# The end of a hybrid encoder step: one more accumulating transfer, stores moved to SyncE's queue, means taken a tile ahead

**Profiler page.** One profiled execution on the slowest core, in us unless ns is written; L12 is line 12 of the kernel. 1 busy time (PEld: TensorE's weight loads), 2 busy tenths in 40 slices (PEclk: granted clock), 3 DMA queues, 4 the chain that ended last, 5 costly groups with the idle time before them and its releaser, 6 DMA issues.

```text
span 620.6 us, 8564 instructions
## 1 busy us (share of the span) xinstructions
PE 535.6 (86%) x3138; PEld 294.8 (48%) x3138; DVE 276.0 (44%) x790; ACT 171.8 (28%) x447; POOL 106.1 (17%) x145
## 2 busy tenths in 40 slices
PE   1999999989999998889999999962989999999600
PEld 1786775536777774334555555541323333333100
DVE  1601365666675754534456555328314343222204
ACT  5302244232323222123344333110111221221203
POOL 4000002323241412100000000002712212112111
PEclk9999999999999999989999999975899999999955
DMA  7852105003003003072553011877298999997457
GB/s 250 294 177 84 52 8 197 0 2 135 1 1 136 2 3 136 19 238 93 179 202 146 35 69 51 338 272 250 50 353 258 343 368 353 335 347 272 69 102 262
DMA packets 63968, 100.56 MB, mean 162 GB/s; under 512 B 10333, under 2 KB 43280, under 8 KB 63894
## 3 DMA queue, kind: packets, MB, share of 16 engines
q1 hardware_dynamic: 53306, 76.43, 35.5%
q0 software_dynamic: 4464, 13.39, 9.1%
q10 hardware_dynamic: 6156, 10.19, 4.5%
HBM read 85.53 MB, written 17.61 MB: 166 GB/s over the span
## 4 chain that ended last, share of the span: by engine, by line
PE 46%; DMA 5%; issue 5%; DVE 3%; POOL 2%; ACT 1%; ACTq 1%; SPq 0%; POOLq 0%; DVEq 0%
PE bank L929 11%; PE bank L831 9%; PE bank L950 6%; PE bank L564 5%; PE bank L776 2%; PE bank L795 2%; PE bank L759 2%; PE bank L913 2%; PE bank L853 1%; DMA weight_ring<-x_rows 1%; PE bank L815 1%; DMA slot_tokens<-token_and_weight,router_index 1%; POOL slot_tokens L1268 1%; DMA x_rows<-expert_y,rows_to_add 1%; DMA x_rows<-gate_up,rows_to_add 1%
## 5 line engine op out<-in xcount | busy, mean ns | idle before, releaser
L929 PE MATMUL bank<-weight_ring,expert_xT 128*32 128x512 f32 x336 | 79.3, 599 | 0.0
L929 PE MATMUL bank<-gate_up,expert_xT 128*32 128x512 f32 x432 | 72.2, 606 | 1.3 <-ACT expert_xT L1550 0.6
L552 PE MATMUL bank<-hT,weight_ring 128*128 128x288 f32 x256 | 69.9, 410 | 0.0
L831 PE MATMUL bank<-weight_ring,mixT 128*128 128x512 f32 x128 | 60.0, 602 | 0.0
L552 PEld LDWEIGHTS bank<-hT,weight_ring 128*128 128x128 f32 x256 | 47.0, 190 | 10.9 <-issue 0.5
L1167 POOL TENSOR_TENSOR small<-small 128x1 f32<-128x1 f32 (+5 forms) x25 | 16.7, 674 | 207.5 <-DVE small L1621 207.5
L469 PE MATMUL bank<-hT,weight_ring 128*128 128x288 f32 x192 | 47.6, 408 | 1.1 <-ACT gla_v L1345 0.7
L950 PE MATMUL bank<-down,expert_hiddenT 128*32 128x512 f32 x288 | 43.6, 595 | 0.9 <-ACT expert_hiddenT L1546 0.9
L469 PEld LDWEIGHTS bank<-hT,weight_ring 128*128 128x128 f32 x192 | 36.2, 190 | 11.8 <-issue 1.5
L564 PE MATMUL bank<-weight_ring,hT 128*128 128x512 f32 (+1 forms) x80 | 40.8, 630 | 0.0
L539 PE MATMUL bank<-weight_ring,hT 128*128 128x512 f32 (+1 forms) x80 | 38.5, 598 | 0.0
(11 more groups left out here) (327 smaller groups left out, 840.0 us busy)
## 6 DMA issues: line engine op xcount, KB each, us to landing
down<-in_exp_w_down SPq DMA_DIRECT2D x12, 1024.0 KB, 13.5
weight_ring<-in_w_in SPq DMA_DIRECT2D x5, 2048.0 KB, 8.4
gate_up<-in_exp_w_gate SPq DMA_DIRECT2D x18, 512.0 KB, 9.3
gate_up<-in_exp_w_up SPq DMA_DIRECT2D x18, 512.0 KB, 10.7
weight_ring<-in_exp_w_gate SPq DMA_DIRECT2D x14, 512.0 KB, 8.3
weight_ring<-in_exp_w_up SPq DMA_DIRECT2D x14, 512.0 KB, 9.8
weight_ring<-in_w_out SPq DMA_DIRECT2D x2, 2048.0 KB, 8.5
down_ring<-in_exp_w_down SPq DMA_DIRECT2D x4, 1024.0 KB, 8.8
```

Source lines behind the costliest of these rows:

```text
L552: last = mm(o[:, 0:HALF], w[:, k, j * P:(j + 1) * P], hT[:, k, half], start=(k == 0), stop=(k == KD - 1))
L831: last = mm(bank[3][0:ROWS[i], 0:512], mixT[:, k, T0[i]:T0[i] + ROWS[i]], ring(G_WO0 + hf, 512)[:, k, :], start=(k == 0), stop=(k == KD - 1))
L929: last = mm(o[t, :], xgT[:, q % 2, k, t], w[:, k], start=(k == 0), stop=(k == KD - 1))
```

**Timings so far.**

| what | value |
|---|---|
| median of 3 runs | 619.94 us (618.9 to 621.99) |
| profiled execution, its own time | 622.17 us |
| its span, first to last instruction | 620.6 us |
| busy in the span: PE, DVE, ACT, POOL | 535.6, 276.0, 171.8, 106.1 us |
| transfers | 100.56 MB, 162 GB/s on average |

**Reference program.**

```python
xp = xp + mo                                        # residual after the mixers
xp = xp + hier_moe(rms_norm(xp, norm2_w[i]), *moe_w)  # 16 experts, 2 per token
...
y_prompt = rms_norm(xp, final_norm_w)               # the same for xs, y_sample

def rms_norm(x, w):
    y = xf * lax.rsqrt(jnp.mean(xf * xf, axis=-1, keepdims=True) + EPS) * w
```

**Patch.** The shared rows of the last group leave in two transfers in place of one. Passes 9 and 10 put theirs on partitions 0 to 63 of `yd`; a 64-row transfer takes them between the transfers of pass 10 and pass 11. Pass 11 puts its own on partitions 0 to 31 of a third piece, `yl`, and a 32-row transfer takes them at the end. There are 14 transfers instead of 13, each still waiting for all before it; whoever waited for 13 waits for 14. The five stores go from ACT's list to SP's, behind the five loads, and SP waits for them to land. DVE takes the mean of tile i + 1 ahead of the product of tile i.

```diff
-            return yd[j * SHARE:(j + 1) * SHARE, :]
+            return yd[j * SHARE:(j + 1) * SHARE, :] if j < OWN - 1 else yl[0:SHARE, :]
...
-        yd, wfb = end_rows[:, 0:D], end_rows[:, D:2 * D]
+        yd, wfb, yl = end_rows[:, 0:D], end_rows[:, D:2 * D], end_rows[:, 2 * D:3 * D]
...
-            added(sp, PASSES + 1)
+            added(sp, PASSES + 2)
             for i in range(NT):
                 load(x_out(i), x1_d[T0[i]:T0[i] + ROWS[i], :], f"x{i}_in")
+            for i in range(NT):
+                sp.wait_ge(S("y_normed"), i + 1)
+                load(y_prompt[0, T0[i]:T0[i] + P, :] if i < NT - 1 else y_sample[0], x_out(i), "y_final")
+            sp.wait_ge(S("y_final"), 16 * NT)
...
             def add_rows(q):
-                added(pool, q)
+                added(pool, q + (q == PASSES - 1))
...
-            def add_last_shared():
-                added(pool, PASSES)
-                index = bass.IndirectOffsetOnAxis(ap=rid[0:CAP, PASSES:PASSES + 1].bitcast(U32), axis=0)
-                g.indirect_dma_start(out=x1_d, out_offset=index, in_=yd[0:CAP, :], in_offset=None, compute_op=ALU.add
+            def add_last_shared(rows, n, col, after):
+                added(pool, after)
+                index = bass.IndirectOffsetOnAxis(ap=rid[0:n, col:col + 1].bitcast(U32), axis=0)
+                g.indirect_dma_start(out=x1_d, out_offset=index, in_=rows[0:n, :], in_offset=None, compute_op=ALU.add
                                      ).then_inc(S("y_added"), 16)
...
-            add_last_shared()
+                if q - 4 == PASSES - 2:
+                    add_last_shared(yd, CAP - SHARE, PASSES, PASSES - 1)
+            add_last_shared(yl, SHARE, PASSES + 1, PASSES + 1)
...
-            for i in range(NT + 1):
-                if i < NT:
-                    r = ROWS[i]
-                    act.wait_ge(S(f"x{i}_in"), 48 if i < 2 else 32)
-                    squares(i, r, x_out(i).rearrange("p (a b) -> p a b", a=2), mixT[0:r, 0:2, 0:512], "final_sq")
-                if i >= 1:
-                    n = i - 1
-                    r = ROWS[n]
-                    act.wait_ge(S("y_normed"), n + 1)
-                    dst = y_prompt[0, T0[n]:T0[n] + r, :] if n < NT - 1 else y_sample[0]
-                    store(dst, x_out(n), "y_final")
-
+            for i in range(NT):
+                r = ROWS[i]
+                act.wait_ge(S(f"x{i}_in"), 48 if i < 2 else 32)
+                squares(i, r, x_out(i).rearrange("p (a b) -> p a b", a=2), mixT[0:r, 0:2, 0:512], "final_sq")
...
-            act.wait_ge(S("y_final"), 16 * NT)
...
-            def final(i):
-                r = ROWS[i]
-                dve.wait_ge(S("final_sq"), i + 1)
-                if i == 0:
-                    dve.wait_ge(S("norm_rows_in"), 32)
-                mean(A_SSQ + i, A_MS + i, 1, r, D, "final_mean")
-                dve.wait_ge(S("final_rms"), i + 1)
-                v.scalar_tensor_tensor(out=x_out(i), in0=x_out(i), scalar=col(A_RS + i, 1, r),
-                                       in1=wfb[0:r, :], op0=ALU.mult, op1=ALU.mult).then_inc(S("y_normed"), 1)
-
-            for i in range(NT):
-                final(i)
+            dve.wait_ge(S("norm_rows_in"), 32)
+            for i in range(NT + 1):
+                if i < NT:
+                    dve.wait_ge(S("final_sq"), i + 1)
+                    mean(A_SSQ + i, A_MS + i, 1, ROWS[i], D, "final_mean")
+                if i >= 1:
+                    n = i - 1
+                    dve.wait_ge(S("final_rms"), n + 1)
+                    v.scalar_tensor_tensor(out=x_out(n), in0=x_out(n), scalar=col(A_RS + n, 1, ROWS[n]),
+                                           in1=wfb[0:ROWS[n], :], op0=ALU.mult, op1=ALU.mult).then_inc(S("y_normed"), 1)
```

More of the change, by code:

```diff
@@ L208, in encoder_layer @@
         idp, _, e = sb("token_sum", [P, 2, 2], at=e)
-        rid, _, e = sb("rows_to_add", [P, PASSES + 1], I32, at=e)
+        rid, _, e = sb("rows_to_add", [P, PASSES + 2], I32, at=e)
         onehot, _, e = sb("slot_one_hot", [P, 2, NT, P], BF16, at=e)
@@ L1274, in _ @@
                     add_rows(q - 4)
-            add_last_shared()
+                if q - 4 == PASSES - 2:
+                    add_last_shared(yd, CAP - SHARE, PASSES, PASSES - 1)
+            add_last_shared(yl, SHARE, PASSES + 1, PASSES + 1)
             pool.wait_ge(S("max_count"), 1)
             fullest = pool.value_load(ri[0:1, 60:61], min_val=0, max_val=TOK)
-            added(pool, PASSES + 1)
+            added(pool, PASSES + 2)
             with pool.If(fullest > CAP):
@@ L1572, in _ @@
             fullest = act.value_load(ri[0:1, 60:61], min_val=0, max_val=TOK)
-            added(act, PASSES + 1)
+            added(act, PASSES + 2)
             with act.If(fullest > CAP):
@@ L2056, in slot_tokens @@
                 drained(dve, ("ids", q))
-                shared = rid[CAP:P, q + OWN:q + OWN + 1] if q < SPLIT else rid[j * SHARE:(j + 1) * SHARE, PASSES:PASSES + 1]
+                if q < SPLIT:
+                    shared = rid[CAP:P, q + OWN:q + OWN + 1]
+                elif j < OWN - 1:
+                    shared = rid[j * SHARE:(j + 1) * SHARE, PASSES:PASSES + 1]
+                else:
+                    shared = rid[0:SHARE, PASSES + 1:PASSES + 2]
                 v.tensor_copy(rid[0:CAP, q:q + 1], ri[0:CAP, 16 + q:17 + q])
```

**Outcome.** New time over old: 1.004, so close to no change.

The changed kernel takes 622.44 us in the median (19 runs) against 620.71 of the kernel before (19 runs); the ratio is 1.004, 95% interval 1.002 to 1.0059. By the ratio that is some 2.5 us more (1.2 to 3.7), where 2.2 were forecast; the two medians themselves lie 1.7 us apart, inside that interval.

A forecast was written before the change was run, and what follows sets the result against it. The prediction took the last 37 us, one chain of waiting transfers, loads and final steps with no matrix work beside it, as the bound. +2.87 for the split and -0.6 for the end gave +2.2: 622.2 us, range 620.2 to 625.0.

The forecast's parts named there:

- No hole before pass 11: POOL's transfers: pass 11's rows are ready 2.6 us before they may be sent, so the 64-row transfer delays them.
- The price of 64 + 32 rows for 96, +2.87: POOL's last transfers: 64 rows at 4.44 us and 32 at 3.53 replace 96 at 5.35; +2.87 us with gaps.
- Rival A: POOL's two small transfers: a small add costs as much as a large one, +5.0 us in sum, 624.9; chance 0.17.
- rival C: Added transfer covered (617.5) or small adds landing after 2.2 us (618.6), so the kernel is faster; together chance 0.10.
- The end, -0.6: Loads to last product: stores on SP and means ahead end the last product at 14.5 instead of 15.13, -0.6 us.
- what the store can do is disturb the loads: Final loads: the last tenth of a megabyte took nearly 3 us beside the stores; undisturbed loads would gain 0.73.
- Rival B: The end gains nothing: late loads have their own reason and products wait for the next tile; +3.1, 623.0; chance 0.15.
- The prediction's own sign of being wrong: Second part: wrong if the fourth load lands over 9.5 us after the first load's issue, or SP's queue delays stores.
- the walk through the new order: Tail on ACT and DVE, tile by tile: last product ends at 14.4 with early loads, 15.33 with late; 14.5 taken.
- the loss of 0.2: Tail with means ahead: if loads land as late as before, the last product ends at 15.33, a loss of 0.2.
- ACT is not held by the stores: ACT's squares in the tail: the first four each began when a load landed, so moving stores alone is worth nothing.
- The sum, +2.2: Whole kernel: +2.87 for the transfers and -0.6 for the end give +2.2 us, median 622.2 us.

The follow-up runs named there:

- e5: Changed kernel with pass 9's 32 shared rows sent between the transfers of passes 9 and 10, 64 rows at the end; ratio 0.9993 to the kernel before.
- e2: Changed kernel with stores back on ACT and each mean beside its product, keeping only the 64 + 32 row split; ratio 1.0055 to the kernel before.
- e3: Changed kernel with each mean beside its product again, stores staying on SP; ratio 1.0057 to the kernel before.
- e4: Changed kernel with the five stores back on ACT, means still a tile ahead; ratio 1.0095 to the kernel before.
- e6: Changed kernel with SP issuing the first store only after the fifth load has landed; ratio 1.0038 to the kernel before.
- e1: Kernel before with only stores on SP and means a tile ahead, 96 shared rows in one transfer; ratio 1.0 to the kernel before.
- e8: Changed kernel with the 64-row transfer split into two of 32 rows, 15 transfers in all; ratio 1.0115 to the kernel before.
- e7: Changed kernel with 96 shared rows of passes 7 to 9 sent between transfers of passes 9 and 10, 64 at the end; ratio 0.9966 to before.

**Why the prediction held, point by point.**

**No hole before pass 11: right.** The 64 rows went out when pass 10's had landed, 585.59, and pass 11's at 590.70. e5 shows the other side: the hole lies one pass earlier, and there a 32-row transfer cost nothing.

**The price of 64 + 32 rows for 96, +2.87: right.** In this pair of executions it was +3.31, but that is one pair. A over the five profiles with the split (changed, e2, e3, e4, e6) is 21.41 on average, 20.65 to 21.88, and over the two without (before, e1) 18.56: +2.86. By parts: 32 rows land in 3.5 to 3.6 (forecast 3.53), 64 in 4.3 to 4.9 (forecast 4.44, a little low), 96 in 5.2 to 5.4, 128 in 6.0 to 6.5. That is some 0.9 per 32 rows over a fixed 2.6. Rival A, all small adds at 5.35, is refuted; so is rival C's 2.2. The page "DMA: Bandwidth & Descriptors" of the Trainium skill says to coalesce small transfers (section "Rules for kernel authors"), and e8 agrees with it (7.47 us in place of 5.11), though e5 and e7 show a place where one more costs nothing or pays. By its fit (section "Anatomy of one DMA — SWDGE (gpsimd) path") 32 rows of 4 KB add some 0.3 us, an estimate from its figure. The traces have 0.9 for rows that are added in DRAM, three times as much.

**The end, -0.6: the reason wrong, the size near it by luck and not resolved.** The step that failed is "what the store can do is disturb the loads". The prediction read the slow last tenth of a megabyte as the work of the stores beside it; e6 has the same slow end with no store under way, and late loads all the same. Rival B's premise, that the late loads are late for a reason of their own, is the true one. The prediction's own sign of being wrong, a fourth load later than 9.5, was just not met in the changed kernel (9.48), but was in e6 (9.59) and e8 (9.62); and the squares of tiles 2, 3 and 4 were not back to back, since those of tile 3 waited 1.11 us for their load.

Nor was the walk through the new order right in its parts. It gave each mean 0.2 us of DVE's time between products, while a mean runs almost within the gap (611.70, product at 611.77). And it let the power steps take no longer, while they take 1.52 us beside a product, which keeps the fourth product waiting (0.39). The two errors nearly cancel: in all six profiles with the new order the last product ends 5.44 us after the fourth squares begin, and the walk had 5.5 to 5.7.

What the end gains therefore hangs on the loads. Before, with late loads, the last product ended 15.13 - 9.86 = 5.27 us after the fourth squares began. Loads as late as that make the new order slower by 5.44 - 5.27 = 0.17, the loss of 0.2 that the prediction had for this case. The late profiles (changed, e6, e8: B 14.9 to 15.1) lie below 15.13 only because their loads came a little earlier (9.48 to 9.62). With early loads the new order comes to 13.2 to 14.1, where the old is held at 14.6 by its own products (e2).

An estimate from these rows puts both orders on the same loads. The old order would end at 14.6, or 5.27 after the fourth squares where that is later. Over the six profiles with the new order that makes 14.72 on average, and their B is 14.34. That is a gain of 0.4, made up of three losses of 0.17 and three gains of 0.5 to 1.4. No timing here resolves that; e1, the second part alone, has 1.0 (0.9969 to 1.003). Whether it matters to the loads which queue the stores are on, no run shows.

**"ACT is not held by the stores": true of the one trace it was read from, not of the kernel.** e2 shows ACT held by them when loads are early. That moving the stores alone is worth nothing held all the same (e3 against e2). But e4 shows that with the means ahead the stores must leave ACT's list, or the end takes 2.9 us longer than in the changed kernel. The two edits of the end are one edit.

The sum, +2.2, so came out at +2.5 (1.2 to 3.7). The first part carries it, as forecast: e2, the first part alone, has the whole loss.

**What to carry to other kernels.**

Where transfers must wait for one another, count them as well as their rows: a further one costs its fixed share in full, here some 2.6 us or as much as 90 rows, unless there is a place in the chain where its issuer waits for something else. Look for that place by comparing when the data is ready with when the transfer before has landed; a further transfer cost some 3 us at one place and nothing one pass earlier. What fits there can also take rows from the transfers behind it (e7). And before taking one trace's idle time for a property of the kernel, look at the same wait in a second trace: the landing of the same five loads differed by some 2 us between executions.

**What the runs showed of the hardware.**

A power step of GpSimd on 128x1 elements takes 0.55 us alone and 1.52 beside a product of VectorE with two operands of 128x1024 (1.28 us). In the changed kernel the one that began at 611.93 ended at 613.46, 0.41 after the product that began at 611.77 and ended at 613.05; the chain of waits has it as:

```profile
611.93 1.53 POOL small L1171
```

The Trainium skill's page "GPSIMD Engine Reference", section "Specifications", says that GpSimd's ways into the on-chip memory are shared with VectorE and that instructions with two inputs there contend; the traces agree: the power step is short where no product runs and outlasts the product where one does. This is the rule that the prediction should have weighed.

Five loads of 2.36 MB in all, issued alike within 2.4 us, had the fourth in use anywhere from 7.7 to 9.9 us after the first issue, with stores beside them or without. It shows in the third load already: its squares begin 7.1 to 7.4 us after the first issue in the late executions (before, changed, e6, e8) and 6.0 to 6.7 in the early ones (e1, e5, e7), while no store was issued before 6.6. The cause stays open.
